# Weight-high-half products of five projections joined into one 512-column matmul, with split accumulators

## The edit

The five 256-column sections hold the high and low activation halves in one tile, and one matmul multiplies the weights' high half with both, 512 columns into one whole PSUM bank: columns 0 to 255 take high times high, and the low weights' product; columns 256 to 511 take high times low. ScalarE copies the first half out and VectorE adds the second. The sigmoid of GB moves from ScalarE's evacuation of GB into section WM. The branch outputs are no longer scaled into a buffer by VectorE: ScalarE scales them from PSUM to the high half and VectorE scales and subtracts from PSUM to the low half. In VectorE's stream the evacuation now comes before the section's other work ("extra").

```diff
...
 
         return nc.alloc_sbuf_tensor_at(name, shape, dt, offset=work + offset)
 
-    hi_h = at("hi_h", [P, KB, S], 0, F32R)
-    lo_h = at("lo_h", [P, KB, S], 8704, F32R)
+    h_parts = at("h_parts", [P, 2, KB, S], 0, F32R)
+    hi_h, lo_h = h_parts[:, 0], h_parts[:, 1]
     hres = at("hres", [P, TT, D], 17408)
     F = 25600
 
...
     att = at("att", [P, 3 * P], F + 54080)
     junk = at("junk", [P, P], F + 36864)
 
-    ym_hi = at("ym_hi", [P, KB, T], F, F32R)
-    ym_lo = at("ym_lo", [P, KB, T], F + 8192, F32R)
-    ya_hi = at("ya_hi", [P, KB, T], F + 36864, F32R)
-    ya_lo = at("ya_lo", [P, KB, T], F + 45056, F32R)
+    ym_parts = at("ym_parts", [P, 2, KB, T], F, F32R)
+    ya_parts = at("ya_parts", [P, 2, KB, T], F + 36864, F32R)
+    ym_hi, ym_lo = ym_parts[:, 0], ym_parts[:, 1]
+    ya_hi, ya_lo = ya_parts[:, 0], ya_parts[:, 1]
     sg2 = at("sg2", [P, KB, T], F + 55616)
     merged = at("merged", [P, KB, T], F + 28672)
     mtmp = at("mtmp", [P, 2, T], F + 53248)
...
                 act.copy(whi[:, b, :].rearrange("p (k c) -> p k c", c=P), piece(section, blk, kh)).then_inc(s.hi_ready, 1)
 
         def evacuate(section, blk, odd):
-            if section in (WM, WA):
-                return
-
             act.wait_ge(s.pieces_used, blk * 2 + (PIECES * section + 2 + NBUF))
             src = ps[:, bank(section, odd), :]
             b1 = bass.ds(blk, 1)
+            if section in (WM, WA):
+                if section == WA:
+                    act.wait_ge(s.merged_s, blk + 1)
+                act.copy(mtmp[:, odd:odd + 1, :], src[:, 0:T].unsqueeze(1)).then_inc(s.half_out, 1)
+                return
             if section == XM:
                 act.copy(xm[:, b1, CONV - 1:], src[:, 0:S].unsqueeze(1)).then_inc(evac[XM], 1)
             elif section == KA:
                 act.copy(ka[:, b1, :], src[:, 0:S].unsqueeze(1)).then_inc(evac[KA], 1)
             elif section == QA:
-                act.mul(qa[:, b1, :], src[:, 0:T].unsqueeze(1), AD ** -0.5).then_inc(evac[QA], 1)
+                act.mul(qa[:, b1, :], src[:, 0:T].unsqueeze(1), AD ** -0.5).then_inc(s.half_out, 1)
             elif section == VA:
                 act.copy(vat[:, b1, :], src[:, 0:S].unsqueeze(1)).then_inc(evac[VA], 1)
             elif section == GA:
-                act.copy(sg[:, b1, :], src[:, 0:T].unsqueeze(1)).then_inc(evac[GA], 1)
+                act.copy(sg[:, b1, :], src[:, 0:T].unsqueeze(1)).then_inc(s.half_out, 1)
             else:
-                act.activation(sg2[:, b1, :], src[:, 0:T].unsqueeze(1), ACT.Sigmoid).then_inc(evac[GB], 1)
+                act.copy(sg2[:, b1, :], src[:, 0:T].unsqueeze(1)).then_inc(s.half_out, 1)
 
         def stream(section, following, extra=None):
 
...
                 squares(h - 1)
         squares(AH - 1)
 
-        def branch_hi(full, hi_sem, hi):
-
-            def step(blk, odd):
-                act.wait_ge(full, blk + 1)
-                act.copy(hi[:, bass.ds(blk, 1), :], mtmp[:, odd:odd + 1, :]).then_inc(hi_sem, 1)
-            return step
-
-        ym_step = branch_hi(s.ym_full, s.ym_hi_s, ym_hi)
+        turned = ps[:, 4:8, :].rearrange("p a (b c) -> p (a b) c", c=T)
+
+        def ym_step(blk, odd):
+
+            act.wait_ge(s.ym_t, 2)
+            act.wait_ge(s.ym_lo_s, blk + 1)
+            act.mul(ym_hi[:, blk:blk + 1, :], turned[:, blk:blk + 1, :], chan[:, C_MG + blk:C_MG + blk + 1]).then_inc(s.ym_hi_s, 1)
+
+        def ya_and_gate(blk, odd):
+
+            act.wait_ge(s.ya_t, 1)
+            act.wait_ge(s.ya_lo_s, blk + 1)
+            b1 = bass.ds(blk, 1)
+            act.mul(ya_hi[:, b1, :], turned[:, b1, :], chan[:, C_AG:C_AG + 1]).then_inc(s.ya_hi_s, 1)
+            act.wait_ge(evac[GB], blk + 3)
+            act.activation(sg2[:, b1, :], sg2[:, b1, :], ACT.Sigmoid).then_inc(s.sg2_ready, 1)
 
         def gate_and_hi(blk, odd):
             ym_step(blk, odd)
...
 
         def evacuate(section, blk, odd):
 
-            if section not in (WM, WA):
+            if section not in HALVED:
                 return
-            dve.wait_ge(s.pieces_used, blk * 2 + (PIECES * section + 2 + NBUF))
-            src = ps[:, bank(section, odd), 0:T].unsqueeze(1)
+            dve.wait_ge(s.half_out, blk + (KB * HALVED.index(section) + 1))
+            src = ps[:, bank(section, odd), T:2 * T].unsqueeze(1)
             b1 = bass.ds(blk, 1)
-            if section == WM:
+            half = mtmp[:, odd:odd + 1, :]
+            if section == QA:
+                dve.scalar_tensor_tensor(out=qa[:, b1, :], in0=src, scalar=AD ** -0.5, in1=qa[:, b1, :], op0=ALU.mult,
+                                         op1=ALU.add).then_inc(evac[QA], 1)
+            elif section == GA:
+                dve.tensor_tensor(sg[:, b1, :], src, sg[:, b1, :], ALU.add).then_inc(evac[GA], 1)
+            elif section == GB:
+                dve.tensor_tensor(sg2[:, b1, :], src, sg2[:, b1, :], ALU.add).then_inc(evac[GB], 1)
+            elif section == WM:
+                dve.tensor_tensor(half, src, half, ALU.add).then_inc(s.halves_added, 1)
                 dve.wait_ge(s.sg_ready, blk + 1)
-                dve.tensor_tensor(merged[:, b1, :], src, sg[:, b1, :], ALU.mult).then_inc(evac[WM], 1)
+                dve.wait_ge(s.halves_added, blk + 1)
+                dve.tensor_tensor(merged[:, b1, :], half, sg[:, b1, :], ALU.mult).then_inc(evac[WM], 1)
             else:
-
-                dve.wait_ge(s.merged_s, blk + 1)
-                dve.tensor_tensor(mtmp[:, odd:odd + 1, :], src, sg2[:, b1, :], ALU.mult).then_inc(evac[WA], 1)
-
+                dve.tensor_tensor(half, src, half, ALU.add).then_inc(evac[WA], 1)
+                dve.wait_ge(s.sg2_ready, blk + 1)
                 dve.wait_ge(evac[WA], blk + 3)
-                dve.tensor_tensor(merged[:, b1, :], mtmp[:, odd:odd + 1, :], merged[:, b1, :],
-                                  ALU.add).then_inc(s.merged_s, 1)
-
-        def stream(section, following, extra=None, per=0, ahead_of=None):
+                dve.tensor_tensor(half, half, sg2[:, b1, :], ALU.mult).then_inc(s.halves_added, 1)
+                dve.wait_ge(s.halves_added, blk + (KB + 1))
+                dve.tensor_tensor(merged[:, b1, :], half, merged[:, b1, :], ALU.add).then_inc(s.merged_s, 1)
+
+        def stream(section, following, extra=None, per=0):
             n0 = own.n
 
             def close(blk, odd):
 
-                if section == WA:
-                    evacuate(section, blk, odd)
+                evacuate(section, blk, odd)
                 if extra:
                     extra(blk, odd)
-                if section != WA:
-                    evacuate(section, blk, odd)
 
             if section in (XM, GB, WA):
 
                 for blk in range(KB - 2):
-                    if ahead_of:
-                        ahead_of(blk, blk % 2)
                     split(section, blk + 1, (blk + 1) % 2)
                     close(blk, blk % 2)
             else:
                 with dve.Fori(0, KB // 2 - 1) as i:
                     own.base = i * (2 * per)
                     for j in range(2):
-                        if ahead_of:
-                            ahead_of(i * 2 + j, j)
                         split(section, i * 2 + (j + 1), (j + 1) % 2)
                         close(i * 2 + j, j)
                 assert own.n == n0 + 2 * per
                 own.base = 0
                 own.n = n0 + (KB - 2) * per
-            if ahead_of:
-                ahead_of(KB - 2, 0)
             split(section, KB - 1, 1)
             close(KB - 2, 0)
-            if ahead_of:
-                ahead_of(KB - 1, 1)
             if following in (OG, "out"):
                 split_half_row(following, 0)
                 split_half_row(following, 1)
...
             dve.tensor_tensor(o4[:, some, :], o4[:, some, :], rstda[:, some].unsqueeze(2).to_broadcast([P, n, AV]),
                               ALU.mult).then_inc(s.ya_ready, 1)
 
-        def branch(full, hi_sem, lo_sem, hi, lo, gain):
-
-            def scale(blk, odd):
-
-                dve.wait_ge(lo_sem, blk + 1)
-                dve.tensor_scalar(mtmp[:, odd:odd + 1, :], turned[:, bass.ds(blk, 1), :], gain(blk), None,
-                                  ALU.mult).then_inc(full, 1)
+        turned = ps[:, 4:8, :].rearrange("p a (b c) -> p (a b) c", c=T)
+
+        def branch(hi_sem, lo_sem, hi, lo, gain):
 
             def low(blk, odd):
                 dve.wait_ge(hi_sem, blk + 1)
                 b1 = bass.ds(blk, 1)
-                dve.tensor_tensor(lo[:, b1, :], mtmp[:, odd:odd + 1, :], hi[:, b1, :].bitcast(F32),
-                                  ALU.subtract).then_inc(lo_sem, 1)
-
-            dve.sem_inc(lo_sem, 2)
-            return scale, low
-
-        turned = ps[:, 4:8, :].rearrange("p a (b c) -> p (a b) c", c=T)
-        dve.wait_ge(s.ym_t, 2)
-        scale, low = branch(s.ym_full, s.ym_hi_s, s.ym_lo_s, ym_hi, ym_lo,
-                            lambda blk: chan[:, bass.ds(blk + C_MG, 1)])
```

(63 more changed lines are left out.)

## The computation

```python
proj = h @ w_in[l]
xm, o_pre, i_pre, f_pre, qa, ka, va, ga, gb = jnp.split(proj, split_points, axis=-1)
y_m = mlstm_branch(xm, o_pre, i_pre, f_pre, valid, ...)
y_a = diff_attn_branch(qa, ka, va, valid, ...)
merged = jax.nn.sigmoid(ga) * (y_m @ w_branch_m[l]) + jax.nn.sigmoid(gb) * (y_a @ w_branch_a[l])
h = layer_norm(DN_ALPHA * h + merged @ w_out[l], ln1_g[l], ln1_b[l])
ffn = group_moe(h, w_router, router_bias, w_gate_e[l], w_up_e[l], w_down_e[l])
h = layer_norm(DN_ALPHA * h + ffn, ln2_g[l], ln2_b[l])
```

## The kernel as it stood

| what | value |
|---|---|
| median of three runs | 779.58 us (778.72 to 779.71) |
| profiled execution: span (its own time stands in no record, so the median stands beside it) | 777.8 us (779.58 us) |
| mean granted clock of TensorE | 0.988 of full speed |
| busy: PE, DVE, ACT | 744.4, 344.5, 253.7 us |
| chain that ended last: PE, SPq (the DMA queue's issues), DVE, DMA | 69%, 17%, 6%, 5% |

### Profiler output for the unedited kernel

The page is one execution under the profiler, slowest core; times in us unless marked ns, Lnnn a source line. Parts: engine busy times, 40 slices in busy tenths (PEclk is TensorE's granted clock), DMA queues, the critical chain, the costliest instruction groups (busy, mean ns, idle before and its releaser), DMA issues.

```text
span 777.8 us, 12443 instructions
## 1 busy us (share of the span) xinstructions
PE 744.4 (96%) x4408; PEld 453.7 (58%) x4409; DVE 344.5 (44%) x857; ACT 253.7 (33%) x537; POOL 27.8 (4%) x56
## 2 busy tenths in 40 slices
PE   8999999999999999989999999999999998898894
PEld 6978789997889999843333333333333332332341
DVE  7687566535768777574213221222213211211205
ACT  5665434547667555421111101111111101101111
POOL 3032000000001000000000000000000000000000
PEclk9999999999999999999999999999999999999997
DMA  9795414335050875989999999999999999999994
GB/s 279 309 349 217 172 46 166 138 132 214 2 213 5 323 297 233 430 321 393 420 428 428 424 428 427 429 423 432 428 421 433 428 421 431 428 421 430 425 423 162
DMA packets 39075, 251.42 MB, mean 323 GB/s; under 512 B 6177, under 2 KB 13426, under 8 KB 24194
## 3 DMA queue, kind: packets, MB, share of 16 engines
q1 hardware_dynamic: 38896, 250.93, 78.9%
q10 hardware_dynamic: 146, 0.04, 0.0%
HBM read 249.91 MB, written 1.05 MB: 323 GB/s over the span
## 4 chain that ended last, share of the span: by engine, by line
PE 69%; SPq 17%; DVE 6%; DMA 5%; issue 2%; ACT 1%; POOL 0%; DVEq 0%; ACTq 0%; POOLq 0%
PE ps L2236 26%; PE ps L1823 8%; PE ps L1825 8%; PE ps L1824 8%; DMA down_x<-in_w_down_e_dram 5%; SPq L604 4%; PE ps L2183 3%; SPq L623 2%; SPq L589 2%; PE ps L1900 2%; PE ps L2190 1%; PE ps L2171 1%; SPq L601 1%; DVE xc L1216 1%; SPq L616 1%
## 5 line engine op out<-in xcount | busy, mean ns | idle before, releaser
L2236 PE MATMUL ps<-raw,xg 128*64 128x512 f32 x512 | 117.0, 608 | 9.1 <-DMA raw<-in_w_gate_e_dram 6.1
L1823 PE MATMUL ps<-hi_h,whi 128*128 128x272 f32 (+1 forms) x384 | 111.7, 291 | 0.4 <-DVE wlo L1133 0.3
L1825 PE MATMUL ps<-hi_h,wlo 128*128 128x272 f32 (+1 forms) x384 | 109.5, 285 | 0.0
L1824 PE MATMUL ps<-lo_h,whi 128*128 128x272 f32 (+1 forms) x384 | 109.2, 284 | 0.0
L1133 DVE TENSOR_TENSOR wlo<-raw,whi 128x512 fp32r<-128x512 f32 x128 | 82.6, 687 | 37.9 <-ACT whi L765 37.3
L2236 PEld LDWEIGHTS ps<-raw,xg 128*64 128x64 f32 x512 | 37.9, 140 | 85.4 <-issue 76.3
L765 ACT CAST whi<-raw 128x512 fp32r<-128x512 f32 (+1 forms) x128 | 74.1, 618 | 14.7 <-PE ps L1825 12.3
L1823 PEld LDWEIGHTS ps<-hi_h,whi 128*128 128x128 f32 x384 | 72.4, 189 | 4.3 <-issue 2.5
L1825 PEld LDWEIGHTS ps<-hi_h,wlo 128*128 128x128 f32 x384 | 72.5, 189 | 0.0
L1824 PEld LDWEIGHTS ps<-lo_h,whi 128*128 128x128 f32 x384 | 72.4, 189 | 0.0
L2236 PE MATMUL ps<-gate_x,xg 128*64 128x512 f32 x256 | 56.9, 594 | 6.5 <-DMA gate_x<-in_w_gate_e_dram 6.5
(11 more groups left out here) (365 smaller groups left out, 1174.0 us busy)
## 6 DMA issues: line engine op xcount, KB each, us to landing
raw<-in_w_down_e_dram SPq DMA_DIRECT2D x16, 2048.0 KB, 32.9
gate_x<-in_w_gate_e_dram SPq DMA_DIRECT2D x15, 2048.0 KB, 32.0
raw<-in_w_in_dram SPq DMA_DIRECT2D x28, 1024.0 KB, 9.2
raw<-in_w_gate_e_dram SPq DMA_DIRECT2D x14, 2048.0 KB, 35.7
raw<-in_w_up_e_dram SPq DMA_DIRECT2D x14, 2048.0 KB, 37.1
down_x<-in_w_down_e_dram SPq DMA_DIRECT2D x8, 2048.0 KB, 35.7
up_x_right<-in_w_up_e_dram SPq DMA_DIRECT2D x16, 1024.0 KB, 36.2
up_x_left<-in_w_up_e_dram SPq DMA_DIRECT2D x8, 2048.0 KB, 36.3
```

Source lines behind the costliest of these rows:

```text
L1823: mm(o, w1, hi[:, k, c0:c0 + n], start=(k == 0), stop=False)
L1824: mm(o, w1, lo[:, k, c0:c0 + n], start=False, stop=False)
L1825: last = mm(o, w2, hi[:, k, c0:c0 + n], start=False, stop=(k == KB - 1))
L2236: last = mm(ps[r0:r0 + SLOTS, bank_no, :], lhs[:, k % 4, k // 4, :], w[:, k % 2, 512 * c:512 * c + 512], start=(k == 0), stop=(k == KB - 1))
```

## Timing with the edit

Change in run time: +0.79%.

With the change the kernel takes 785.72 us in the median (784.16 to 786.32, four runs) against 779.34 us before (778.72 to 779.71): the ratio is 1.0079, with a 95% interval of 1.0062 to 1.0096. The profiled execution of after took 784.16 us, the shortest of its four, and its span is 782.3 us.

A forecast was written before the change was run, and what follows sets the result against it. TensorE was taken to bound the kernel up to the first expert, shifting the DMA-fed expert stage behind it. Costs of 4.6 us less 2.6 us gained made some 2 us slower, shaded to 1.4: 781.0 us, between 777.8 and 783.8.

The forecast's parts named there:

- The last low half of the attention output: End of WM: the last low half for WA now follows VectorE's last evacuation of WM; TensorE waits about 1.8 us.
- The wait at the end of GB: End of GB: the chain ends about 1.7 us after the last matmul, where TensorE waited 0.5 us: 1.2 us more.
- The table load of 1.28 us: GB: the sigmoid table load now stands between the first block's evacuation and a later block's split; TensorE waits about 1 us.
- The first weight pieces of "out": Start of "out": its first pieces come about 0.6 us late.
- the costs: Section ends, the sigmoid table load and the first pieces of "out": together 4.6 us lost.
- the gain, 2.6 us from four sections: QA, GA, GB and WM: joining saves about 0.01 us, 64 times a section, 0.6 us each, 2.6 us together.
- the shading: Whole sum: some 2 us slower cut to 1.4 us, since the joined matmul may hide more of its neighbour's start.
- a low product that costs only its columns: Four sections: 0.03 us saved for each k, 7 us, time near 777 us; chance of any faster result 0.17.
- In WA the forecast was no gain: WA: joining buys nothing, as VectorE's four 256-column operations and two splits per block make it as busy as TensorE.
- the delay goes on to the end: Expert stage: its DMA stream starts when TensorE arrives and runs nearly full, so time moves by TensorE's earlier net gain.

## Afterwards

### Why the prediction was wrong in size and in range

The prediction was a slowdown of some 2 us by the sum of its terms, shaded to 1.4 us (781.0 us, 777.8 to 783.8). The direction was right; the time, 785.72 us, lies above the range.

The main cause of the outcome is the waits of TensorE in sections GB and WM, which come from the new order of the work on VectorE and ScalarE and not from the joined matmul. With that order alone turned back in sections GB and WM, and everything else of the change kept, the kernel took 779.61 us, 0.9998 of the time before (0.9989 to 1.0008); with the change whole it is 1.0079. The trace of that kernel shows the three waits at 0, 0.2 and 0.7 us where the change has 1.0, 1.65 and 2.3 us. From the start of QA to the first expert it is 6.1 us shorter than the changed kernel; 4.0 us of that are these waits, and 1.5 us are TensorE's lower clock at the start of WA, which came behind the longest of them and is gone with it.

- The last low half of the attention output was forecast to come behind the evacuation of WM, for a wait of 1.8 us. Right in mechanism; it was 2.27 us. With the order turned back in WM alone it was 0.66 us, and the time 782.45 us.
- The wait at the end of GB was forecast at 1.2 us more. It went from 0.51 to 1.65 us, 1.14 us more.
- The table load of 1.28 us was forecast to cost about 1 us. It cost 1.02 us. The trace has the sigmoid 0.02 us behind the load's end. The Trainium skill, "ScalarE: Activation LUTs", section "What ACT_TABLE_LOAD costs", gives about 1283 ns for the load, which agrees, and about 1380 ns of drain beside it, which would make 2.66 us; no such time stands before or behind the load here, and the measurement decides.
- The first weight pieces of "out" were forecast 0.6 us late. TensorE waited 0.91 us, for the third of them.

So the costs, 4.6 us in the forecast, came to 5.3 us. **The step that failed is the gain, 2.6 us from four sections, and the shading on top of it.** The forecast took 0.01 us for each of 64 products, 0.6 us in each of QA, GA, GB and WM, from starts read to a hundredth. QA, which has no wait in either kernel, went from 22.77 to 22.41 us: 0.36 us, 0.006 for each product, a joined matmul and its low product taking 0.350 us of the stream where three matmuls took 0.356. Once the waits are taken off, what is left is 0.16 us in GB (1.02 and 1.14 of waits against 2.00 of loss) and 0.33 us in WM (2.27 against 1.94); the first joined matmul behind a wait also holds the stream for 0.33 us in place of 0.23, and that is counted against the gain here. VA and GA together lost 0.50 us, in two half-blocks of GA. That makes 0.35 us in all. The loss in GA comes from the split accumulators and not from the join: with three matmuls put back and the rest of the change kept, the two half-blocks were just as late, and in the first of them VectorE's added sum stands right ahead of the work that TensorE waits for. In the same kernel TensorE's stages from QA through WM took 1.05 us longer than with the join, so the join saves about that in these four sections, in place of 2.6 us. The shading toward a larger gain went the wrong way. The rival that was named, a low product that costs only its columns, was worth 7 us in the forecast and didn't show: the next matmul still starts 0.11 to 0.12 us behind it.

In WA the forecast was no gain, VectorE being as busy as TensorE. With the order turned back in GB and WM, and the clock full, WA took 23.55 us against 23.13 before: a loss of 0.4 us, which the forecast had at zero.

What it didn't have at all is the clock. In the changed kernel's profile TensorE ran at 0.53 of full speed for 3.4 us behind the wait at WM's end, and WA took 25.04 us where it took 23.58 at full clock, 1.46 us less. But the kernel before had a fall of its own, 0.79 granted from 336 to 344 us, that this profile doesn't have, and from the start of "out" to the first expert the changed kernel was 0.41 us quicker in spite of its 0.91 us of wait, which makes 1.3 us for that fall. With nine added matmuls in the wait at WM's end the clock stayed full there, but the fall went back to 336 to 352 us, and the time stayed at 785.7 us. Between the kernel before and the changed one the clock is therefore nearly even, and it is not what made the change slower in these two profiles. It does flatter the kernel with the order turned back in GB and WM, whose profile has no fall up to the first expert: that kernel gets there 0.49 us sooner than the kernel before, and with a fall like that one's 1.3 us it would get there some 0.8 us later, by this estimate. That the change with that order costs nothing net is shown by the time, 779.61 us, and not by the stages.

The sum to the first expert is 5.64 us by the traces where the forecast had 2: 2.25 us by the missing gain, 0.7 by the costs, 0.4 by WA, and some 0.1 by the clock. That the delay goes on to the end held up to 540 us, where the fetches of the experts' weights still start 5.65 us late; the spans of the profiled pair end 4.5 us apart, and the medians lie 6.4 us apart. Where the other runs of the changed kernel, at 785.6 to 786.3 us, spend 1.5 to 2.2 us more than the profiled one is open. Their mean granted clocks were 0.990, 0.990 and 0.987 against its 0.989: two of the three had a clock no lower, so a further fall of the clock is not seen in those two.

### What to carry to other kernels

Joining two matmuls that share weights saves little while the streamed columns stay: here 0.006 us of 0.356 for each product. Set such a gain by the starts of a long stretch, over hundreds of matmuls, since the hundredth of a microsecond read from two rows was nearly twice the true gain. When an evacuation becomes two steps on two engines, look at every operation that stood beside it in program order and feeds the next stage: put that operation ahead of the evacuation, and keep a table load ahead of a wait rather than behind it. A sum added on an engine costs time where it stands right ahead of what TensorE waits for, as in GA here. Before paying to keep TensorE's clock up in one wait, see whether the fall doesn't just come in a later stretch.

### What the runs showed of the hardware

The clock falls did not follow the longest wait alone. A wait of 1.65 us (end of GB) was followed by full clock, one of 2.27 us by 0.53 over 3.4 us; with that wait filled, the fall came some 58 us later (0.82 at 340 to 344 us, 0.76 at 344 to 348 us) behind waits of less than 1 us, in a stretch where the changed kernel with the same waits kept full clock. With the order turned back in WM alone, and its wait at 0.66 us, the clock stayed full there and fell to 0.79 at 336 to 344 us. With the order turned back in GB and WM the windows from 336 to 352 us show 1.00 and the kernel reached the first expert with no fall.

Matmuls of 256 columns with a new 128-column weight each start 0.12 us apart, against 0.107 us for 256 columns at 2.4 GHz. The Trainium skill, "TensorE: Matmul & The Clock Gate", section "Back-to-back issue gap", has columns over 2.4 GHz and 2.5 ns for a lone matmul's gap, which makes an estimate of 0.109 us, and says itself that at small sizes this is too little, since it leaves out the weight load. The rows here lie 0.01 us above it, which agrees.
